# Seven edits at the borders between stages of a one-core, three-layer transformer kernel: loads on two queues, a finer first input tile, tiles moved into other stages

## The chip, the cores and the metric

The kernel runs on one NeuronCore of one Trainium2 chip. The metric is the device time of one execution in microseconds; the time given for a kernel is the median of its runs. One further execution was recorded by the hardware profiler, and all rows below come from that one.

## The reference, cut to what matters

Everything is float32, with 512 tokens of width 1024. A first block (short convolution branch and latent attention with 8 heads, each gated and summed, then a gated FFN and a per-layer embedding) is followed by a second block of two layers (gated linear attention with a memory branch; three-branch sparse attention with a memory branch), each with its FFN.

```python
u = _rmsnorm(h, g_mix_pre[i]);  z = u @ w_in[i]
ya = a_b * _causal_dwconv3(a_c * a_x, conv_a_w[i]);  ya = ya @ w_a_out[i]
ob = _chunk_causal_attention(q_full, k_full, v);     yb = ob @ w_b_out[i]
mixed = jax.nn.sigmoid(gate_a) * ya + jax.nn.sigmoid(gate_b) * yb
h = h + _rmsnorm(mixed @ w_o[i], g_mix_post[i])                  # then the FFN, then e * g
...
kv = (rmsnorm(h, kv_norm) @ w_kv)       # keys and values of three branches, shared
o = rmsnorm(o, out_norm) * jax.nn.silu(g_out)                    # end of gla_mixer
h = h + (concat(main, memory) @ w_out);  h = h + conv_ffn(rmsnorm(h, norm_ffn), ...)
```

A norm's root is not applied before the product: the product runs on the raw rows times the gain, and the root of each token multiplies the result.

## The kernel before

**Layout.** Activations lie feature-major: `h[128, 8, 512]` holds 8 tiles of 128 features by 512 tokens. Each float32 factor of a matmul is split into a high part of TensorE's fast type and the rest (`xhi`, `xlo`, `whi`, `wlo`), and `three` issues three matmuls per piece (high x high, low x high, high x low). A weight piece is 128x128; eight pieces are one unit of 1024 columns.

**Weights.** SyncE loads unit after unit into `wraw` (2 slots), GpSimd splits each into `whi` and `wlo` (4 slots, `RING`; L721 and L723). `loaded`, `w_split` and `w_used` are the semaphores. The first unit is split in two parts (L731, L734), so that `w_first` comes early.

**TensorE's order** is written out by hand. `spread` goes over the 8 input tiles with three output tiles open at once, so that it can start when the first input tile is there; `stationary` makes one output tile after another (8 pieces each), `stationary_loop` the same in a hardware loop, `moving` makes token-major tiles with the input as the stationary operand. Output tiles rotate over the four PSUM banks of `acc`. A tile is opened by waiting on `acc_free`, which VectorE (or ScalarE) raises when it has taken the tile four earlier. `sc` and `pp` are two banks each, for everything else; `pv` is the second of `pp`.

**Start.** SyncE issues the input in four loads of two tiles, with two weight units between them; ScalarE issues all gain columns (`col`) and the constants, waits for the columns and then makes high parts and squares (`ahead`, `square`), VectorE the low parts (`lows`, L1614). Meanwhile TensorE runs `idle(24)`, matmuls on zeros.

**Roots.** `sum_features` (L1025, L1028) sums the squares over features with TensorE, ScalarE takes the root, VectorE the reciprocal (L1587), and `spread_roots` (L1044) spreads it over the partitions; both calls sit between pieces of a tile at a hand-chosen place. VectorE copies the result to `rstd` (L1594), and at the start also makes `rstd2 = rstd * rstd` (L1820), before it takes the first tile (L1829).

**Latent attention.** The eight tiles of `ya @ w_a_out` come just before `attention(plan_a, ...)`, whose rounds pass through `scores` (L1138, TensorE), VectorE (L1728), ScalarE (L2462), GpSimd (L772), and seven rounds later back to TensorE for transposes (L1157) and values (L1175). VectorE multiplies each of the eight tiles into `sg` (L1915) and then enters its rounds.

**Gated linear attention.** Eighteen rounds (`G_ROUNDS`, numbered from 0) of `decays` (TensorE), `raised` (ScalarE's exp, L2648), `decayed` (VectorE, L2080 to L2103), and with a lag of two `products` (TensorE, L1376, L1372) and `placed` (VectorE, L2115, L2118). ScalarE applies Silu to the output gates in two parts (`gates`, L2634): part 1 after round 9, part 2 after the last round. GpSimd multiplies the gates by a gain (L797) and splits the memory branch's output `mo` (L800, L803). Then, for each of the 4 token tiles: `gla_out` (L1434, L1436), ScalarE's squares (L2665), VectorE's `og_norm` (L2152), TensorE's `og_turn` (transposes, L1450), ScalarE's high part (L2678) and VectorE's low part (L2165). Only then comes the output projection, a `spread` in the order `MEM_FIRST`: memory tiles 6 and 7 first.

**Shared keys and values.** `spread` and five `stationary` tiles give keys and the inputs of the compression; two calls of `moving` then give the values of two branches, 256 columns each, eight token-major tiles in all. ScalarE takes the first four (L2701), VectorE the others (L2212, between `lows`), and ScalarE prepares the next product's high parts (`ahead`).

Of the kernel before, what the change touches and what calls it, by code (L numbers as in the profile page):

```python
# [17 lines left out]
P = 128  # L18
S = 512
TT = S // P  # L20
# [30 lines left out]
N_IDLE = 24  # L51
# [14 lines left out]
MEM_FIRST = (6, 7, 0, 1, 2, 3, 4, 5)  # L66
MEM_SECOND = (0, 6, 7, 1, 2, 3, 4, 5)
# [33 lines left out]
def weight_units(a):  # L101
# [76 lines left out]
    for j in (3, 5):  # L178
        u.extend(_pack(_moving(w, j * nk, nk)))
# [18 lines left out]
def _column_layout():  # L198

    at, where = 0, {}  # L200
    for name, n in [("mix_pre", 8), ("q_lat", 3), ("kv_lat", 2), ("mix_post", 8), ("ffn_pre", 8),
# [4 lines left out]
                    ("eps", 1), ("inv", 1), ("quarter", 1), ("halfpi", 1), ("sign", 1), ("valid", 1)]:  # L206
# [5 lines left out]
COL, N_COL = _column_layout()  # L212
ROW = {"bgate": 0, "onorm": GH * GDK, "cb2r": GH * GDK + GDV}
# [182 lines left out]
def build_program(nc, weights, x_t, p_t, mem_t, cols, rws, positions, rel, wgate, consts, chunk, buckets,  # L396
# [148 lines left out]
    def plain(ap):  # L545
# [3 lines left out]
    names = ("in_wn in_wn2 wn_ready lr_raw w_open w_first w_split out_ready out_done w_used w_hi acc_free x_ready acc_ready ss_added rs_ready rt_ready rq_ready rs_taken "  # L549
# [6 lines left out]
             "dm_ready la_raw lah_ready ml_ready me_ready mn_ready mt_ready mc_ready gn_ready o_ready keys_done mv_ready mo_hi mo_ready zeroed fin_ready fin_roots fin_done").split()  # L556
# [128 lines left out]
    def _(sp):  # L685
# [27 lines left out]
    def _(pool):  # L713
# [12 lines left out]
        def split_first():  # L726

            pool.wait_ge(loaded[0], 16)
            pool.sem_inc(sem["w_open"], 1)
            for part, done in ((slice(0, WIDE * P), "w_first"), (slice(WIDE * P, UNIT), "w_split")):  # L730
# [89 lines left out]
    def _(pe):  # L820
# [39 lines left out]
        def spread(x_hi, x_lo, arrivals=None, between=None, order=range(KD)):  # L860
# [8 lines left out]
            for turn, k in enumerate(order):  # L869
# [4 lines left out]
                for m in range(WIDE):  # L874
                    if turn == 0:
                        open_tile(t + m)
# [6 lines left out]
                    three(bank(t + m), whi[:, slot, c:c + P], wlo[:, slot, c:c + P], x_hi[:, k, :],  # L883
                          x_lo[:, k, :], turn == 0, turn == KD - 1, piece % 8 == 0 and un > 0,
                          sem["acc_ready"] if turn == KD - 1 else None)
                    un += piece % 8 == 7
            t += WIDE
# [226 lines left out]

        def attention(plan, s, pts, between=None, meanwhile=None):
# [80 lines left out]
        def feed_forward(squared):  # L1196
# [5 lines left out]
            stationary(xhi, xlo, KD, 1, between=None if squared else {(0, 2): squares, (0, 4): roots})  # L1202
# [7 lines left out]

        idle(N_IDLE)
        pe.wait_ge(sem["in_const"], 16)
        spread(xhi, xlo)
        xs += KD
        stationary(xhi, xlo, KD, 1, between={(0, 2): lambda: sum_features(KD), (0, 4): lambda: spread_roots(rstd)})
# [39 lines left out]
        stationary(p_hi, p_lo, 2, KD, between={(3, 0): lambda: sum_features(KD), (4, 0): lambda: spread_roots(rstd)})  # L1255
# [103 lines left out]
        def products(turn):  # L1359
# [3 lines left out]
            for j in range(2 if part < 4 else 0):  # L1363
# [15 lines left out]
                t += 1  # L1379

# [40 lines left out]
        def gla_out(i):  # L1421

            if i == 0:
                pe.wait_ge(sem["g_ready"], e_done - 2)
                pe.wait_ge(sem["acc_free"], t)
# [36 lines left out]
        pe.wait_ge(sem["mo_ready"], 2)  # L1462
        spread(xhi, xlo, {0: xs + 2 * TT}, order=MEM_FIRST)
# [71 lines left out]
    def _(dve):  # L1535
# [80 lines left out]
        def entry(gain):  # L1616

            nonlocal his
            for k in range(KD - 1):
                residual(k)  # L1620
# [167 lines left out]
        dve.wait_ge(sem["in_col"], 16)  # L1788

# [6 lines left out]
        roots(rstd)  # L1796
# [23 lines left out]
        did(V.tensor_tensor(rstd2[:, :], rstd[:, :], rstd[:, :], ALU.mult))  # L1820
# [92 lines left out]
        for i in range(KD):  # L1913
            dve.wait_ge(sem["sig_ready"], i + 1)
            give(V.tensor_tensor(sg[:, i, :], sg[:, i, :], take(), ALU.mult))  # L1915
        dve.wait_ge(sem["in_chunk"], 16)
        softmaxes(plan_a, s_a, pt_a)
# [256 lines left out]
        entry("nffn1")  # L2174
# [35 lines left out]
        def stream_values(j):  # L2210
            for i in range(TT):
                give(V.tensor_scalar(vn[j][:, i, :], take(P, NG * NDH), rstd_t[:, i:i + 1], None, ALU.mult))  # L2212

# [13 lines left out]
        lows("nmix1", 0, KD // 2)  # L2227
        stream_values(1)
        nw = NG * NCMP

        lows("nmix1", KD // 2, KD)
# [100 lines left out]
    def _(act):  # L2332
# [42 lines left out]
        def highs(gain, then_square=True, after={}):  # L2375

            nonlocal src
            for k in range(KD):
# [8 lines left out]
                n.did(ins, sem["hi_ready"], False)  # L2387
                if then_square:
                    act.wait_ge(sem["act_step"], n.at(sem["act_step"]))
# [98 lines left out]
        load(col[:, :], cols, "in_col")  # L2488
        load(const[:, :], consts, "in_const")
        act.wait_ge(sem["in_col"], 16)  # L2490
        warm(ACT.Sqrt)
        for k in range(KD):
            act.wait_ge(in_x[k // 2], 16)
            ahead("mix_pre", k, k + 1, False)
            square(h[:, k, :], ebank[2:])
# [294 lines left out]
```

## Time and profile before

| | us |
|---|---|
| median of three runs (2084.85 to 2086.1) | 2085.92 |
| the profiled execution's own time | 2086.42 |
| its span in the trace, first to last instruction | 2084.4 |
| TensorE busy / VectorE / ScalarE / GpSimd | 2064.3 / 989.9 / 577.7 / 1274.1 |

The span leaves out about 2 us of the execution's own time, before the first and behind the last instruction. TensorE is idle for 20.1 us of the span. Busy time of matmuls is modelled from their starts, so a busy TensorE is not one at its full rate; what a piece costs is read from the distance of starts.

### The profile page before, as it was taken

Reading aid. Unit: us, or ns where it says so; the run is one execution under the profiler, and the core shown is the slowest. Engines: PE = TensorE matmul, PEld = TensorE weight load, DVE = VectorE, ACT = ScalarE, POOL = GpSimd, SP = SyncE. Lnnn points to the kernel's source line nnn. Section 1 sums busy time; section 2 is a strip of 40 time slices with the busy share of each in tenths; the row PEclk is TensorE's granted clock in tenths of the full one; section 3 lists DMA queues with packets and bytes.
Section 4 is the critical chain, followed back from the end, with each engine's and each line's share of the span. In section 5 each row is a group of like instructions: output and inputs, shape, how many; then the busy total and the mean of one; then the engine's idle time right before and its main releaser. Section 6 shows DMA issues by size and latency. Waiting matters only on the chain.

```text
span 2084.4 us, 30148 instructions
## 1 busy us (share of the span) xinstructions
PE 2064.3 (99%) x10256; PEld 1676.5 (80%) x10256; DVE 989.9 (47%) x1732; ACT 577.7 (28%) x1144; POOL 1274.1 (61%) x846
## 2 busy tenths in 40 slices
PE   9999999999999999999999999999999999999998
PEld 7888768888888887899788888888875488888887
DVE  5452464655551055566355555334367635555311
ACT  3211343422220044323342222000237622222100
POOL 6666537866666668332656666666555566666663
PEclk9999999999999999999999999999999999999999
DMA  5332373323233343211123323334410023323332
GB/s 180 99 90 92 95 94 121 112 91 100 96 100 109 109 139 99 71 62 41 51 94 98 99 93 101 101 110 138 142 41 2 11 91 92 99 94 97 101 104 77
DMA packets 55316, 194.58 MB, mean 93 GB/s; under 512 B 5923, under 2 KB 6243, under 8 KB 54980
## 3 DMA queue, kind: packets, MB, share of 16 engines
q1 hardware_dynamic: 49680, 178.80, 27.0%
q10 hardware_dynamic: 5556, 14.69, 3.2%
q8 instruction: 52, 0.85, 0.2%
q14 instruction: 28, 0.23, 0.0%
HBM read 187.45 MB, written 6.03 MB: 93 GB/s over the span
## 4 chain that ended last, share of the span: by engine, by line
PE 58%; issue 1%; DVE 1%; ACT 0%; POOL 0%; POOLq 0%; DVEq 0%; ACTq 0%
PE acc L852 16%; PE acc L855 16%; PE acc L856 16%; PE acc L1138 2%; PE sc L1157 2%; PE pp L1175 2%; PE acc L1376 1%; PE acc L922 0%; PE pp L1182 0%; DVE s_m L2055 0%; PE acc L1089 0%; PE acc L1298 0%; PE pp L1044 0%; PE sc L1354 0%; PE acc L990 0%
## 5 line engine op out<-in xcount | busy, mean ns | idle before, releaser
L723 POOL TENSOR_TENSOR wlo<-wraw,whi 128x1024 fp32r<-128x1024 f32 x332 | 801.4, 2414 | 27.7
L721 POOL TENSOR_SCALAR whi<-wraw 128x1024 fp32r<-128x1024 f32 x332 | 351.1, 1058 | 639.9 <-PE acc L852 599.8
L852 PE MATMUL acc<-xhi,whi 128*128 128x512 f32 x1768 | 693.7, 392 | 4.2 <-DVE xlo L1650 1.8
L856 PE MATMUL acc<-xlo,whi 128*128 128x512 f32 x1768 | 689.0, 390 | 0.0
L855 PE MATMUL acc<-xhi,wlo 128*128 128x512 f32 x1768 | 688.8, 390 | 0.0
L852 PEld LDWEIGHTS acc<-xhi,whi 128*128 128x128 f32 x1768 | 332.2, 188 | 79.6 <-issue 5.8
L856 PEld LDWEIGHTS acc<-xlo,whi 128*128 128x128 f32 x1768 | 332.1, 188 | 70.0
L855 PEld LDWEIGHTS acc<-xhi,wlo 128*128 128x128 f32 x1768 | 332.4, 188 | 67.8 <-issue 0.2
L856 PE MATMUL acc<-flo,whi 128*128 128x512 f32 x528 | 205.4, 389 | 0.0
L852 PE MATMUL acc<-fhi,whi 128*128 128x512 f32 x528 | 205.4, 389 | 0.0
L855 PE MATMUL acc<-fhi,wlo 128*128 128x512 f32 x528 | 205.4, 389 | 0.0
L1690 DVE TENSOR_TENSOR u<-acc,rstd 128x512 f32<-128x512 f32 x132 | 91.3, 692 | 203.1 <-PE acc L856 184.4
L2440 ACT ACTIVATE sc<-u,col 128x512 f32<-128x512 f32 x132 | 103.3, 783 | 275.4 <-DVEq L373 273.6
L1660 DVE TENSOR_TENSOR h<-h,acc 128x512 f32<-128x512 f32 x32 | 21.9, 686 | 220.9 <-PE acc L856 220.8
L1700 DVE SCALAR_TENSOR_TENSOR sc<-u,col,sc 128x512 f32<-128x512 f32 x132 | 99.7, 755 | 35.1 <-DVE sc L1701 15.6
L856 PEld LDWEIGHTS acc<-flo,whi 128*128 128x128 f32 x528 | 99.1, 188 | 20.7
L855 PEld LDWEIGHTS acc<-fhi,wlo 128*128 128x128 f32 x528 | 99.1, 188 | 20.7
L852 PEld LDWEIGHTS acc<-fhi,whi 128*128 128x128 f32 x528 | 99.1, 188 | 20.4
L1701 DVE SCALAR_TENSOR_TENSOR sc<-u,col,sc 128x512 f32<-128x512 f32 x132 | 99.7, 755 | 19.4 <-DVE sc L1700 5.1
L2356 ACT ACTIVATE pp<-h 128x512 f32<-128x512 f32 x39 | 23.3, 597 | 273.7 <-DVEq L373 226.4
L772 POOL TENSOR_SCALAR s<-s,stat,gt 128x128 f32<-128x128 f32 (+3 forms) x96 | 57.1, 607 | 40.7 <-DVE stat L1737 40.7
L2446 ACT ACTIVATE fhi<-pp 128x512 f32 x66 | 39.6, 600 | 146.1 <-DVE pp L1705 146.1
(390 smaller groups left out, 2454.3 us busy)
## 6 DMA issues: line engine op xcount, KB each, us to landing
wraw<-in_weights SPq DMA_DIRECT2D x333, 512.0 KB, 3.5
distances<-vr ACTq DMA_DIRECT2D x1, 3840.0 KB
toep<-distances ACTq DMA_DIRECT2D x4, 768.0 KB, 10.4
h<-in_x_t SPq DMA_DIRECT2D x4, 512.0 KB, 8.0
mem<-in_mem_t ACTq DMA_DIRECT2D x2, 1024.0 KB, 15.1
w<-in_weights ACTq DMA_DIRECT2D x1, 2048.0 KB, 10.6
out_t<-h SPq DMA_DIRECT2D x8, 256.0 KB, 2.2
dmf<-in_sums ACTq DMA_DIRECT2D x1, 576.0 KB, 6.1
```

What stands on the lines that cost most here:

```text
L721: nc.gpsimd.tensor_scalar(whi[:, j, :], wraw[:, j % RAW, :], 1.0, 1.0, ALU.mult, ALU.mult).then_inc(sem["w_hi"], 1)
L723: nc.gpsimd.tensor_tensor(wlo[:, j, :], wraw[:, j % RAW, :], plain(whi[:, j, :]), ALU.subtract).then_inc(sem["w_split"], 1)
L772: nc.gpsimd.tensor_scalar(p_, p_, r, c["gate"](j, e) if c["gate"] else 1.0, ALU.mult, ALU.mult).then_inc(sem["pn_ready"], 1)
L852: m = nc.tensor.matmul(o, a_hi, b_hi, start=start, stop=False)
L855: nc.tensor.matmul(o, a_lo, b_hi, start=False, stop=False)
L856: m = nc.tensor.matmul(o, a_hi, b_lo, start=False, stop=stop)
L1138: nc.tensor.matmul(acc[:, plan.bank(c["item"] + 2 * j + e), 0:x["n"]], x["q"][0], x["k"], start=True, stop=True).then_inc(sem["sc_ready"], 1)
L1157: m = nc.tensor.transpose(sc[:, e, b * P:(b + 1) * P], s[:, 2 * c["slot"] + e, a:a + P], ident)
L1690: give(V.tensor_tensor(u[:, half, 2:], src, rstd[:, :], ALU.mult))
L1700: did(V.scalar_tensor_tensor(c, u[:, half, 1:S + 1], w[1], c, ALU.mult, ALU.add))
L1701: n.did(V.scalar_tensor_tensor(c, u[:, half, 0:S], w[0], c, ALU.mult, ALU.add), sem["c_ready"])
L2440: n.did(A.activation(conv[half], u[:, half, 2:], ACT.Identity, scale=w2, bias=b), sem["a_ready"])
```

## The change

1. **Loads.** SyncE issues input tiles 0 and 1 each alone, then pairs, then the constants and most of `col`. ScalarE issues the first 9 columns (`mix_pre` and `eps`, moved to the front), the first 384 columns of weight unit 0, the rest of it, and unit 1. `idle` runs 12 matmuls instead of 24.
2. **First root.** `rstd2` is made from the PSUM bank and `rstd`, directly behind the copy.
3. **Root positions.** `spread_roots` moves one piece later at four places: in the first product, in the first FFN's, in the embedding's and in the shared keys'.
4. **Latent attention.** The eighth tile of `ya @ w_a_out` leaves `stationary` and is made in `pv`, one piece (`branch_part`) behind each of the attention's rounds 0 to 3; VectorE takes it at its step 5.
5. **Memory values.** ScalarE's `memory_values` moves from behind the square of tile 0 to between the high part and the square of tile 1.
6. **Gated linear attention.** `gates(2, ...)` runs behind round 14. `gla_out(0)` waits head by head instead of for all. Three of the 24 pieces of the output projection's `spread` (`MEM_BEGUN`) are done before the last `og_turn`; two of its output tiles lie in `sc` instead of `acc`.
7. **Values.** One call of `moving` with 512 columns replaces two with 256; ScalarE takes all, between `ahead` of tile 6 and of tile 7.

```diff
-N_IDLE = 24
+N_IDLE = 12
+MEM_BEGUN, MEM_BANKS = ((0, 0), (0, 1), (1, 0)), 2
...
-        for j in range(4):
+        sp.dma_start(h[:, 0, :], x_t[:, 0, :]).then_inc(sem["in_first_x"], 16)
+        sp.dma_start(h[:, 1, :], x_t[:, 1, :]).then_inc(in_x[0], 16)
+        for j in range(1, 4):
             sp.dma_start(h[:, 2 * j:2 * j + 2, :], x_t[:, 2 * j:2 * j + 2, :]).then_inc(in_x[j], 16)
-            if j < RAW:
-                load(j, j)
+        sp.dma_start(const[:, :], consts).then_inc(sem["in_const"], 16)
+        sp.dma_start(col[:, N_SOON:], cols[:, N_SOON:]).then_inc(sem["in_col"], 16)
...
+        def branch_part(k):
+            if k == 0:
+                pe.wait_ge(sem["rs_taken"], bc)
+            slot, c = (un - 1) % RING, (KC_ + k) * P
+            three(pv[:, :], whi[:, slot, c:c + P], wlo[:, slot, c:c + P], yhi[:, k, :], ylo[:, k, :], k == 0, k == KC_ - 1,
+                  done=sem["ya_ready"] if k == KC_ - 1 else None)
...
-            stationary(xhi, xlo, KD, 1, between=None if squared else {(0, 2): squares, (0, 4): roots})
+            stationary(xhi, xlo, KD, 1, between=None if squared else {(0, 2): squares, (0, 5): roots})
...
-        stationary(xhi, xlo, KD, 1, between={(0, 2): lambda: sum_features(KD), (0, 4): lambda: spread_roots(rstd)})
+        stationary(xhi, xlo, KD, 1, between={(0, 2): lambda: sum_features(KD), (0, 5): lambda: spread_roots(rstd)})
...
-        stationary(yhi, ylo, KC_, KD)
+        stationary(yhi, ylo, KC_, KD - 1)
...
-        attention(plan_a, s_a, pt_a)
+        attention(plan_a, s_a, pt_a, {TT + V_LAG - 1: lambda: pe.wait_ge(sem["ya_taken"], 1)},
+                  {g: lambda g=g: branch_part(g) for g in range(KC_)})
...
             for hd in range(GH):
                 vcols = slice(hd * GDV, (hd + 1) * GDV)
+                if i == 0:
+                    pe.wait_ge(sem["acc_free"], mark["placed", hd])
...
+        def memory_pieces():
+            pe.wait_ge(sem["w_split"], un + 1)
+            pe.wait_ge(sem["og_ready"], TT - 1)
+            for turn, m in MEM_BEGUN:
+                k, c = MEM_FIRST[turn], (turn * WIDE + m) * P
+                three(sc[:, m, :], whi[:, un % RING, c:c + P], wlo[:, un % RING, c:c + P], xhi[:, k, :], xlo[:, k, :],
+                      turn == 0, False, turn == 0 and m == 0)
...
         for i in range(TT):
+            if i == TT - 1:
+                pe.wait_ge(sem["mo_ready"], 2)
+                memory_pieces()
             og_turn(i)
...
-                                             (0, 2): lambda: spread_roots(rstd)})
+                                             (0, 3): lambda: spread_roots(rstd)})
...
-        moving(xhi, xlo, KD, NG * NDH)
-        moving(xhi, xlo, KD, NG * NDH, release=True)
+        moving(xhi, xlo, KD, 2 * NG * NDH, release=True)
...
-        roots(rstd)
+        invert(rstd)
+        dve.wait_ge(sem["rs_ready"], rs)
+        did(V.tensor_copy(rstd[:, :], pv))
+        n.did(V.tensor_tensor(rstd2[:, :], pv, rstd[:, :], ALU.mult), sem["rs_taken"])
+        dve.wait_ge(sem["in_col"], 16)
...
+        load(col[:, 0:N_SOON], cols[:, 0:N_SOON], "in_soon")
+        soon = WIDE * P
+        load(wraw[:, 0, 0:soon], weights[0, :, 0:soon], "in_first_w")
+        act.dma_start(wraw[:, 0, soon:UNIT], weights[0, :, soon:UNIT]).then_inc(loaded[0], 16)
+        for j in range(1, RAW):
+            act.dma_start(wraw[:, j, :], weights[j]).then_inc(loaded[j], 16)
+        act.wait_ge(sem["in_soon"], 16)
...
-        highs("ffn_pre", after={0: lambda: memory_values(0)})
+        highs("ffn_pre", between={1: lambda: memory_values(0)})
...
                 gates(1, 0, S)
-        gates(2, S, GH * GDV)
+            if turn == 14:
+                gates(2, S, GH * GDV)
...
-        ahead("nmix1", 0, KD)
+        ahead("nmix1", 0, KD - 1)
+        act.wait_ge(sem["keys_done"], 1)
+        for i in range(TT):
...
+        ahead("nmix1", KD - 1, KD)
```

## Rows read from the trace of the kernel before

**Rows 1.** TensorE's waits over the whole span: us in total, times, longest us.

```profile
PE acc L1450 <- DVE o_g L2152: 3.0, 2, 2.3
PE acc L852 <- DVE xlo L1650: 1.8, 2, 0.9
PE acc L852 <- DVE tmp L1829: 1.6, 1, 1.6
...
PE acc L1138 <- DVE sg L1915: 0.5, 1, 0.5
PE acc L1138 <- DVE stat L1728: 0.4, 1, 0.4
```

**Rows 2.** TensorE's L852, 512 columns: count, ns min/median/max, first and last start.

```profile
L852 PE MATMUL acc<-xhi,whi x287: 389/389/390, 1100.0 to 1294.5; 128*128 128x512 f32 x144
```

**Rows 3.** The same line where it makes values, 256 columns.

```profile
L852 PE MATMUL acc<-whi,xhi x64: 277/283/333, 1461.0 to 1483.7; 128*128 128x256 f32 x64
```

**Rows 4.** Stretches: length, TensorE busy (records), granted clock, DMA share, GB/s.

```profile
1.07:5.95 4.88, 4.88 (x23) 1.00 0.81 244
...
1009.47:1012.88 3.41, 3.41 (x10) 0.50 0.00 0
```

**Rows 5.** Timeline of the start: start, us, instruction, idle before and its releaser.

```profile
0.75 0.40 ACTq L2341 DMA_DIRECT2D col<-in_cols  x1
...
6.41 0.20 ACT L2348 ACTIVATE spare<-col 128x1 f32<-128x1 f32 x1 [3.44 <-DMA col<-in_cols]
...
7.99 0.51 POOL L731 TENSOR_SCALAR whi<-wraw 128x384 fp32r<-128x384 f32 x1 [7.54 <-DMA wraw<-in_weights]
8.09 0.69 DVE L1614 TENSOR_TENSOR xlo<-sc,xhi 128x512 fp32r<-128x512 f32 x1 [7.07 <-ACT xhi L2373]
...
9.73 0.47 PE L852 MATMUL acc<-xhi,whi 128*128 128x512 f32 x1 [0.72 <-POOL wlo L734]
```

**Rows 6.** Timeline of the first root and of GpSimd beside it.

```profile
29.93 1.16 PE L1044 MATMUL pp<-rstd,const 128*128 128x128 f32 x8
...
31.13 0.69 DVE L1594 COPY rstd<-pp 128x512 f32<-128x512 f32 x1 [1.25 <-PE pp L1044]
31.62 2.39 POOL L723 TENSOR_TENSOR wlo<-wraw,whi 128x1024 fp32r<-128x1024 f32 x1
...
31.98 2.58 DVE L1820 TENSOR_TENSOR rstd<-rstd 128x512 f32<-128x512 f32 x1
```

**Rows 7.** Timeline of the entry to the first FFN.

```profile
373.87 0.75 DVE L1640 SCALAR_TENSOR_TENSOR sc<-y_o,col,pp 128x512 f32<-128x512 f32 x1 [0.89 <-DVEq L373]
...
375.26 0.74 DVE L1650 SCALAR_TENSOR_TENSOR xlo<-sc,col,xhi 128x512 fp32r<-128x512 f32 x1
```

**Rows 8.** Timeline of the last rounds and the end of gated linear attention.

```profile
982.02 1.25 ACT L2648 ACTIVATE sc<-sc 96x512 f32<-96x512 f32 x2 [1.86 <-PE sc L1355]
...
984.89 1.06 ACT L2648 ACTIVATE pp<-pp 96x512 f32<-96x512 f32 x2 [1.62 <-PE pp L1355]
...
989.90 1.28 ACT L2634 ACT_TABLE_LOAD   x1
991.20 1.06 ACT L2634 ACTIVATE gg<-gg 128x1024 f32<-128x1024 f32 x1
993.75 1.54 PE L1434 MATMUL sc<-vg,at__115 128*128 128x192 f32 x8 [1.22 <-DVE at__115 L2115]
...
1008.36 0.88 PE L1450 MATMUL acc<-const,o_g 128*128 128x128 f32 x6 [2.33 <-DVE o_g L2152]
1010.70 0.42 DVE L2165 TENSOR_TENSOR xlo<-acc,xhi 128x256 fp32r<-128x256 f32 x1 [0.23 <-DVE xlo L2165]
1014.82 0.40 PE L852 MATMUL acc<-xhi,whi 128*128 128x512 f32 x1
```

**Rows 9.** Timeline of the shared keys' first output tiles.

```profile
1438.23 0.69 DVE L2201 TENSOR_TENSOR z<-acc,rstd 64x511 f32<-64x511 f32 x1
1439.20 0.39 PE L852 MATMUL acc<-xhi,whi 128*128 128x512 f32 x1
```

More of the change, by code:

```diff
@@ L726, in split_first @@
         def split_first():
-            pool.wait_ge(loaded[0], 16)
             pool.sem_inc(sem["w_open"], 1)
-            for part, done in ((slice(0, WIDE * P), "w_first"), (slice(WIDE * P, UNIT), "w_split")):
+            for part, done, come in ((slice(0, WIDE * P), "w_first", sem["in_first_w"]),
+                                     (slice(WIDE * P, UNIT), "w_split", loaded[0])):
+                pool.wait_ge(come, 16)
                 nc.gpsimd.tensor_scalar(whi[:, 0, part], wraw[:, 0, part], 1.0, 1.0, ALU.mult, ALU.mult)\
@@ L858, in three, with spread @@
                 m.then_inc(done, 1)
-        def spread(x_hi, x_lo, arrivals=None, between=None, order=range(KD)):
+        def spread(x_hi, x_lo, arrivals=None, between=None, order=range(KD), begun=(), apart=0):
             nonlocal t, un
@@ L874, in spread @@
                 for m in range(WIDE):
-                    if turn == 0:
-                        open_tile(t + m)
+                    if (turn, m) in begun:
+                        continue
+                    if turn == 0 and m >= apart:
+                        open_tile(t + m - apart)
                     piece = turn * WIDE + m
@@ L1254, in _ @@
         xs += 2
-        stationary(p_hi, p_lo, 2, KD, between={(3, 0): lambda: sum_features(KD), (4, 0): lambda: spread_roots(rstd)})
+        stationary(p_hi, p_lo, 2, KD, between={(3, 0): lambda: sum_features(KD), (4, 1): lambda: spread_roots(rstd)})
         mark["ple"] = t
@@ L1461, in _ @@
         assert un == U_MEMORY
-        pe.wait_ge(sem["mo_ready"], 2)
-        spread(xhi, xlo, {0: xs + 2 * TT}, order=MEM_FIRST)
+        spread(xhi, xlo, {0: xs + 2 * TT}, order=MEM_FIRST, begun=MEM_BEGUN, apart=MEM_BANKS)
         xs += 2 * TT
@@ L1912, in _, with last_branch @@
         n.tell(sem["qkv_ready"])
-        for i in range(KD):
+        for i in range(KD - 1):
             dve.wait_ge(sem["sig_ready"], i + 1)
             give(V.tensor_tensor(sg[:, i, :], sg[:, i, :], take(), ALU.mult))
+        def last_branch():
+            dve.wait_ge(sem["sig_ready"], KD)
+            dve.wait_ge(sem["ya_ready"], 1)
+            n.did(V.tensor_tensor(sg[:, KD - 1, :], sg[:, KD - 1, :], pv, ALU.mult), sem["ya_taken"], False)
         dve.wait_ge(sem["in_chunk"], 16)
-        softmaxes(plan_a, s_a, pt_a)
+        softmaxes(plan_a, s_a, pt_a, {KC_ + 1: last_branch})
         t0 = t
@@ L2173, in _ @@
             og_out(i)
-        entry("nffn1")
+        entry("nffn1", MEM_BANKS)
         feed_forward("ffn1")
@@ L2373, in ahead, with highs @@
                 n.did(A.activation(xhi[:, k, :], h[:, k, :], ACT.Identity, scale=C(gain, k)), sem["hi_ready"], False)
-        def highs(gain, then_square=True, after={}):
+        def highs(gain, then_square=True, after={}, between={}):
             nonlocal src
@@ L2387, in highs @@
                 n.did(ins, sem["hi_ready"], False)
+                made = n.at(sem["act_step"])
+                if k in between:
+                    between[k]()
                 if then_square:
-                    act.wait_ge(sem["act_step"], n.at(sem["act_step"]))
+                    act.wait_ge(sem["act_step"], made)
                     square(h[:, k, :])
@@ L2605, in _ @@
         warm(ACT.Sqrt)
-        highs("nmix0", after={0: lambda: memory_values(1)})
+        highs("nmix0", between={1: lambda: memory_values(1)})
         root(rstd, D, tokens=rstd_t[:, :])
@@ L2695, in _ @@
         root(rstd, D, tokens=rstd_t[:, :])
-        act.wait_ge(sem["keys_done"], 1)
-        for i in range(TT):
-            tile = mark["vs"] + i
-            act.wait_ge(sem["acc_ready"], tile + 1)
-            n.did(A.activation(vn[0][:, i, :], acc[:, tile % 4, 0:NG * NDH], ACT.Identity, scale=rstd_t[:, i:i + 1]),
-                  sem["acc_free"], False)
         act.wait_ge(sem["z_done"], 1)
@@ L2711, in _ @@
                               .rearrange("h (p n) -> p h n", n=width)[:, :, 0:S]).then_inc(sem["in_toep"], 16)
-        ahead("nmix1", 0, KD)
+        ahead("nmix1", 0, KD - 1)
+        act.wait_ge(sem["keys_done"], 1)
+        for i in range(TT):
+            tile = mark["vs"] + i
+            act.wait_ge(sem["acc_ready"], tile + 1)
+            for j in range(2):
+                ins = A.activation(vn[j][:, i, :], acc[:, tile % 4, j * NG * NDH:(j + 1) * NG * NDH], ACT.Identity,
+                                   scale=rstd_t[:, i:i + 1])
+                if j == 0:
+                    n.did(ins, sem["act_step"], False)
+                else:
+                    n.did(ins, sem["acc_free"], False)
+        ahead("nmix1", KD - 1, KD)
         nw = NG * NCMP
```

45 lines of the change are left out of this document (20 added, 25 removed).

## The prediction

> **What bounds the kernel.** I read the page's busy shares first, then TensorE's waits, then the distances of its starts. TensorE is busy for 2064.3 of 2084.4 us, so time goes away only where its idle stretches close or its own instructions cost less. Its waits are few [rows 1]: 3.0 us before the transposes of the gated layer, 1.8 for the low parts of two FFN or mixer inputs, 1.6 for the first product's first tile, 0.5 and 0.4 at the start of latent attention. Idle time before the first real matmul is hidden, since matmuls on zeros fill it: that matmul starts at 9.73 [rows 5]. One stretch of 3.41 us runs at a granted clock of 0.50, 1.2 of 2.4 GHz [rows 4]. In steady work a piece of three matmuls takes (1294.5 - 1100.0) / 286 = 0.680 us [rows 2].
>
> **Start (edits 1).** ScalarE could begin only when `col` had come, at 6.41 [rows 5]. From 6.41 to the end of the first low part, 8.09 + 0.69 = 8.78, are 2.37 us, and 0.1 to the matmul's start; the weights' way from 7.99 to the matmul takes 1.74. After the change ScalarE issues five loads, of 0.40 each or somewhat more, then loads its table (1.28, rows 8) and is free at about 0.75 + 2.5 + 1.3 = 4.6. Input tile 0 has 256 KB instead of 512; its time to landing was under 5.7 us for the double size, and lies between half of that and all. I take a landing by 4.6, as nothing but 450 KB stands ahead of it and of the first weights and 244 GB/s flowed on average up to 5.95 [rows 4]. So the first real matmul comes at 4.6 + 2.4 = 7.0, if the weights are there by 5.3. That is 2.7 earlier; bounds 1.2 (landing at 6.1) and 3.0. The 28 pieces up to the first root take 28 x 0.680 = 19.0 of the 20.2 us between 9.73 and 29.93 [rows 5, 6]; the other 1.2 are the sums, the roots and waiting for the first unit's second part. With the split begun 3 us earlier I count 0.3 of it back (bounds 0 and 0.6). The order behind it (constants and most of `col` before unit 2) costs nothing: before, too, all of the input, both units, `col` and the constants were asked for ahead of unit 2, and unit 2 is needed only after 16 pieces, at 17.9. **Sum: 3.0.**
>
> The twelve matmuls on zeros that are left end at about 6.0: 23 records took the first 4.88 us [rows 4], and 24 are needed. They go at half the later pace, and the clock rises at about 5.95. One microsecond without work follows. I take it that the clock stays up; if not, see the rivals.
>
> **First root (edits 2, 3).** `rstd2` took 2.58 us, while a product with one operand in PSUM or a copy from it takes 0.69 [rows 6]. The new form reads PSUM: 1.9 saved on VectorE's way to the first tile, for which TensorE waited 1.6. One piece later for `spread_roots` costs this way 0.68, less about 0.1 that TensorE no longer waits for the reciprocal. **Net 1.3**, and 0.4 to 0.5 of waiting stay.
> L1820 ran beside GpSimd's L723, which held from 31.62 to 34.01, and ended 0.55 behind it. The Trainium skill (SBUF — State Buffer, "Who interferes with whom") says that a VectorE instruction with two SBUF inputs is blocked by a GpSimd one that reads SBUF, and one with at most one SBUF input is not. By this rule the trace agrees and 1.3 holds; if the slowness lay in the product itself, the step would lose 0.6.
>
> **The other three roots (edit 3).** For the shared keys VectorE ends its fourth product on the first tile at 1438.23 + 0.69 = 1438.92, and TensorE opens the tile that needs this at 1439.20 [rows 9]: 0.28 of slack. The shift is 0.57, so a new wait of about 0.4 comes and 0.1 is won at the root: **-0.4**. In the first FFN and in the embedding I take 0 (bounds -0.4 and +0.2 together): at most one piece, 0.68, is shifted, over work that lies beside other pieces.
>
> **Latent attention (edit 4).** Four pieces, 2.7 us of TensorE, are moved, not removed. They now stand in rounds 0 to 3, where TensorE waited 0.5 for VectorE's take of the eighth tile and 0.4 for its scores of round 3 [rows 1]; by the starts these two gaps are some 0.3 longer. Behind a branch piece of 0.68 both are covered. VectorE's take, 0.69, lies at its step 5, when ScalarE's exps are what is late. **1.1**, bounds 0.4 and 1.3.
>
> **Memory values (edit 5).** The wait is real (0.9 of the 1.8 in rows 1), but the order on VectorE decides: `memory_out(0)` waits for ScalarE's values, which wait for TensorE's last memory tile; then come tile 2's products, starting at 373.87, and only then tile 1's low part, at 375.26 [rows 7]. ScalarE's earlier high part of tile 1 does not move that. **0.**
>
> **Gated layer (edit 6).** `gates(2)` behind round 14: ScalarE is free at 982.02 + 1.25 = 983.27; table, Silu and table back are 1.28 + 1.06 + 1.28 = 3.6, so round 15's exp starts at 986.9 instead of 984.89, 2.0 later [rows 8]. TensorE waited until 993.75 for VectorE's last placement, which comes 2.0 later with it. Of these 2.0 us about 1.3 come back: heads 0 and 1 of `gla_out(0)` no longer wait for it, and ScalarE has no Silu and table load left. ScalarE's four squares then end 0.7 later than before, and so does all up to the last `og_turn`: 1008.36 + 0.7 = 1009.1. In front of it TensorE had been idle for 2.33; the three pieces, 2.04, fill it. Behind it stand 3 pieces instead of 6: 1009.1 + 0.6 + 2.04 = 1011.8. The last low part ends at 1011.12 + 0.7 = 1011.8. So input tile 0's pieces start at 1011.9 instead of 1014.82 [rows 8]. **2.9.** In it are 1.7 from the stretch at half clock [rows 4], which began 1.1 us after the longest idle stretch ended; that one is closed now. `mo` is ready in time, as the gates, which come before it on GpSimd, start earlier.
> The Trainium skill (ScalarE: Activation LUTs, "What ACT_TABLE_LOAD costs") adds to the load's 1.28 a drain of about 1.38 for each switch. The row shows none: the load ends at 991.18 and Silu starts at 991.20.
>
> **Values (edit 7).** 64 pieces at (1483.7 - 1461.0) / 63 = 0.360 are 23.1 [rows 3]; 32 at 0.680 are 21.8. **1.3**; down to 0.8 if ScalarE's eight takes, 0.4 each, behind the high part of tile 6 free a bank late.
>
> **Sum:** 3.0 + 1.3 - 0.4 + 1.1 + 2.9 + 1.3 = 9.2. The profiled execution's own time was 2086.4, so 2077.2; it lies 0.5 above the median of the runs, so I expect a median of 2076.8.
>
> **Rivals.**
> (a) Half clock. The trace shows it for the first 4.88 us of work and again for 3.41 us after idle stretches; the change halves the matmuls on zeros and leaves new idle stretches (1 us before 7.0, some 1.6 us at round 17, where TensorE waits for round 15). One such stretch costs 3.41 x 0.5 = 1.7: 2078.5. Against it: waits of 1.6 at 33.7 left the clock up. Chance 0.20.
> (b) The gates' delay passes on in full, 2.0 instead of 0.7: 2078.1. For it: VectorE has no slack there. Chance 0.12.
> (c) A change of table holds ScalarE for as long again as its load, 1.28 more each: round 15 comes 2.6 later still, and 0.3 of the 2.9 is left: 2079.4. The start of Silu 0.02 behind its load speaks against it [rows 8]. Chance 0.04. The drain of the Trainium skill, above, is this case, with 2.8 in place of 2.6.
> (d) The first loads land no earlier than 6.1, as bytes asked for later go beside them: 1.5 less, 2078.3. Chance 0.12.
> (e) Everything lands better, or attention and values give their upper bounds: 2075.2. Chance 0.06.
> (f) It does not do what it says: the pieces in attention push the rounds behind them, the values' bank comes late and the start lands late together with (a) and (b): within 0.2% of before, above 2081.7. Chance 0.04.
> (g) Slower. The mechanism is the clock at the start: a real matmul of 512 columns takes 0.227, at half clock 0.43. To eat 9.2 and 4.2 more, 66 matmuls would have to run so, 28 us from the first on: 2090 and more. Dense work over such a time has no such row. Chance 0.03.
> The forecast has 0.39, with a range of its own from 2075.8 to 2077.8.
>
> **Numbers.** Differences under 0.2%, 4.2 us, count as no change. Faster holds (a) to (e) and the forecast, 0.93; same 0.04; slower 0.03. The range takes (a) to (d) in and part of (e): 2075.0 to 2079.8.
>
> **What would show it.** First L852 at 7.0 and `rstd2` at about 0.7; a wait under 0.5 before L1829's tile, a new one of 0.4 in the shared keys; no wait at the first scores; the low part of tile 1 in the FFN's entry still late by about 1; round 15's exp near 2 us later against round 14, input tile 0's pieces 2.9 earlier against it, at full clock; 32 value pieces in 21.8. The prediction is wrong if the clock drops in a new place or if the loads land after 5.5.

## The result, and the profile after

The changed kernel took **2082.66 us** in the median of 20 executions (2078.34 to 2086.57), the kernel before, run beside it, 2085.81 (2084.53 to 2087.60). The ratio is 0.9982, 95% interval [0.9976, 0.9988]: 3.2 us faster where 9.0 were forecast, outside the range of 2075.0 to 2079.8, and under the 0.2% that the prediction set as the least change that counts. The changed kernel's executions lie 8 us apart, and their time goes with the mean granted clock of the execution: the four at 0.999 took 2078.34 to 2078.95, the six at 0.996 or below 2082.3 to 2086.57. The profiled execution took 2081.69 (span 2079.7, clock 0.998), 4.7 less than before's 2086.4.

TensorE's waits, in the form of [rows 1]:

```profile
PE acc L858 <- POOL wlo L740: 2.9, 2, 1.7
PE acc L858 <- DVE xlo L1683: 2.1, 2, 1.2
PE pp L1371 <- DVE f L2144: 1.6, 1, 1.6
...
PE acc L1469 <- DVE o_g L2193: 0.8, 2, 0.5
...
PE acc L858 <- DVE tmp L1864: 0.4, 1, 0.4
...
PE acc L858 <- DVE z L2242: 0.3, 1, 0.3
```

The 3.0 us ahead of the layer's transposes are down to 0.8, the wait at the first root from 1.6 to 0.4, and the two at the start of latent attention are gone. Two are new: 1.6 at L1371, the decays of the last round, and 2.9 at the start. The stretches by clock, as in [rows 4]:

```profile
4.89:987.93 983.04, 974.38 (x5005) 808.77 (x5005) 484.77 (x813) 286.73 (x528) 610.76 (x382) 1.00 0.34 100
987.93:994.76 6.83, 6.83 (x35) 6.15 (x35) 3.89 (x8) 1.83 (x4) 4.98 (x5) 0.50 0.00 0
994.76:2076.78 1082.02, 1076.09 (x5084) 851.67 (x5082) 496.94 (x907) 290.61 (x617) 658.96 (x456) 1.00 0.28 88
```

The 3.41 us at a granted clock of 0.50 behind the end of the layer are gone; in their place 6.83 us at 0.50 stand earlier, behind the new wait at round 17. ScalarE and TensorE there, as in [rows 8]:

```profile
978.38 1.25 ACT L2690 ACTIVATE sc<-sc 96x512 f32<-96x512 f32 x2 [1.86 <-PE sc L1372]
979.64 1.28 ACT L2676 ACT_TABLE_LOAD   x1
980.94 1.06 ACT L2676 ACTIVATE gg<-gg 128x1024 f32<-128x1024 f32 x1
982.01 1.28 ACT L2690 ACT_TABLE_LOAD   x1
983.31 1.06 ACT L2690 ACTIVATE pp<-pp 96x512 f32<-96x512 f32 x2
...
985.94 0.30 PE L1371 MATMUL pp<-dm,lahi 128*96 128x128 f32 x1 [1.65 <-DVE f L2144]
...
1008.23 0.88 PE L1469 MATMUL acc<-const,o_g 128*128 128x128 f32 x6 [0.26 <-DVE o_g L2193]
...
1011.11 0.50 PE L858 MATMUL sc<-xhi,whi 128*128 128x512 f32 x1
```

Round 15's exp starts 4.93 behind round 14's, before it was 2.87: 2.06 late, as forecast. Input tile 0's pieces start at 1011.11 instead of 1014.82, but TensorE had entered the layer 3.66 earlier already: the layer gives 0.05. The start, as in [rows 5]:

```profile
4.88 0.69 ACT L2406 ACTIVATE sc<-h,col 128x512 f32<-128x512 f32 x1
5.75 0.51 POOL L737 TENSOR_SCALAR whi<-wraw 128x384 fp32r<-128x384 f32 x1 [5.29 <-DMA wraw<-in_weights]
6.34 1.00 POOL L740 TENSOR_TENSOR wlo<-wraw,whi 128x384 fp32r<-128x384 f32 x1
7.48 0.47 PE L858 MATMUL acc<-xhi,whi 128*128 128x512 f32 x1 [1.66 <-POOL wlo L740]
8.51 0.73 POOL L737 TENSOR_SCALAR whi<-wraw 128x640 fp32r<-128x640 f32 x1 [1.17 <-DMA wraw<-in_weights]
9.32 1.54 POOL L740 TENSOR_TENSOR wlo<-wraw,whi 128x640 fp32r<-128x640 f32 x1
11.00 0.47 PE L858 MATMUL acc<-xhi,whi 128*128 128x512 f32 x1 [1.19 <-POOL wlo L740]
```

The first real matmul comes 2.25 earlier, at 7.48. But after three pieces TensorE waits 1.19 for the second part of unit 0, for which GpSimd itself had waited until 8.51, for its load. The fourth piece starts at 11.00 instead of 12.09. Ahead of the first sum over features only 0.8 are left of the 2.25. The first root, the shared keys and the values (minimum, median and maximum in ns), as in [rows 6, 9, 3]:

```profile
30.80 0.69 DVE L1829 COPY rstd<-pp 128x512 f32<-128x512 f32 x1 [1.70 <-PE pp L1052]
31.08 2.39 POOL L728 TENSOR_TENSOR wlo<-wraw,whi 128x1024 fp32r<-128x1024 f32 x1
31.53 0.69 DVE L1830 TENSOR_TENSOR rstd<-pp,rstd 128x512 f32<-128x512 f32 x1
```

```profile
1435.76 0.50 PE L858 MATMUL acc<-xhi,whi 128*128 128x512 f32 x1 [0.30 <-DVE z L2242]
```

```profile
L858 PE MATMUL acc<-whi,xhi x32: 389/389/390, 1457.7 to 1478.8; 128*128 128x512 f32 x32
```

The second product on `rstd` takes 0.69 beside GpSimd, the wait in the shared keys is there with 0.3, and the 32 value pieces take 21.1 + 0.7 = 21.8.

### The profile page after: what moved, and what is told of

Its sections match the earlier page's. It is cut to its first block, busy times and chain, and to the rows that moved or that the text cites. A ratio compares the mean times of both kernels' runs of the same rounds, so it can differ in the third digit from the quotient of the medians.

```text
span 2079.7 us, 29908 instructions
## 1 busy us (share of the span) xinstructions
PE 2061.1 (99%) x10136; PEld 1670.4 (80%) x10136; DVE 985.8 (47%) x1728; ACT 580.7 (28%) x1149; POOL 1274.9 (61%) x846
## 4 chain that ended last, share of the span: by engine, by line
PE 58%; issue 1%; DVE 1%; ACT 1%; POOL 0%; POOLq 0%; DVEq 0%; ACTq 0%
PE acc L858 16%; PE acc L862 16%; PE acc L861 16%; PE acc L1154 2%; PE sc L1173 2%; PE pp L1191 2%; PE acc L1393 1%; PE acc L930 0%; PE pp L1198 0%; DVE s_m L2096 0%; PE acc L1097 0%; PE acc L1315 0%; PE pp L1371 0%; PE pp L1372 0%; PE pp L1052 0%
## 5 line engine op out<-in xcount | busy, mean ns | idle before, releaser
L728 POOL TENSOR_TENSOR wlo<-wraw,whi 128x1024 fp32r<-128x1024 f32 x332 | 801.5, 2414 | 27.7
```

The costliest lines, as they stand in the source:

```text
L728: nc.gpsimd.tensor_tensor(wlo[:, j, :], wraw[:, j % RAW, :], plain(whi[:, j, :]), ALU.subtract).then_inc(sem["w_split"], 1)
```

## The experiments

They ran in four groups, each beside the kernel before. That kernel's median lay between 2084.55 and 2086.81 from group to group, so medians compare well within a group only; between groups the ratio to before, or the records, must bear a difference out. Theory G (the gates) says that the gates' second part behind round 14 delays the last rounds, that this opens the idle stretch of 1.65 us, and that half clock follows it. Its rivals are theory S, that the half clock comes from the start's gaps, and theory T, plain waits without any half clock.

**First group: which part loses.**

```
e1  changed kernel:  -  if turn == 14:
                     -      gates(2, S, GH * GDV)
                     +  gates(2, S, GH * GDV)      # behind the loop
e2  changed kernel:  N_IDLE = 12 -> 24
e3  both
e4  kernel before:   gates(2, ...) behind round 14, nothing else
```

e1. 

> The changed kernel with one line taken back: the gates' second part stands behind the last round again. Theory G (the gates): behind round 14 they put rounds 15 to 17 later by 1.9 us and open an idle stretch of 1.8 us on TensorE, after which 6.8 us run at half clock, in other executions perhaps more. Then this kernel gains 1.9 and about 1.6 on the changed one: 2079.2 or less in the median, its executions agree within 2 us, and no half clock stands at 985 to 995. Theory S (the start): the stretches at half clock that make the changed kernel's executions spread over 8 us come from the first 12 us, with half as many matmuls on zeros and two gaps around the first products. Then the median falls by at most 2 and the spread stays. Theory T (plain terms only): exactly 1.9 less, 2080.8.

e2. 

> The changed kernel with 24 matmuls on zeros ahead of the first product instead of 12, nothing else. Theory S: they close the gap of one microsecond before the first product, the clock is up when it starts, and the spread goes away; median 2079 to 2080, since in the profiled execution the clock had risen by 4.9 anyway. Theory G: the 24 end at about 8.7 to 9, later than the first product could start (7.5), so the kernel is 1.0 to 1.4 later at the first product, of which up to 1.2 are hidden by the wait for unit 0's second part; median 2082.7 to 2084, spread as before.

e3. 

> The changed kernel with both taken back: gates behind the last round, 24 matmuls on zeros. Theory G: as with the gates alone taken back or up to 1.2 slower, 2079 to 2080.5. Theory S: only here and in the kernel with 24 matmuls does the spread vanish, and this one is the fastest of the four, about 2077.

e4. 

> The kernel before with one edit: the gates' second part behind round 14. Theory G: rounds 15 to 17 come 1.9 later, an idle stretch of 1.8 us opens at round 17 and half clock follows it; the kernel before has no shorter end of the layer to give it back, so it is 2 to 5 us slower than before, 2088 to 2090, and its executions spread. Theory of the prediction (1.3 of the 2.0 come back): 2086.0 to 2086.7, within 0.7 of before.

| | median us | range | ratio to before [95%] |
|---|---|---|---|
| before | 2085.27 | 2082.75 to 2087.87 | |
| e1 gates at the end | 2077.03 | 2076.64 to 2077.54 | 0.9960 [0.9947, 0.9974] |
| e2 24 matmuls on zeros | 2080.40 | 2078.14 to 2083.79 | 0.9978 [0.9967, 0.9988] |
| e3 both | 2076.90 | 2076.75 to 2077.28 | 0.9961 [0.9947, 0.9974] |
| e4 gates alone, on before | 2092.06 | 2087.70 to 2094.69 | 1.0035 [1.0022, 1.0049] |

One line taken back gives 5.6 us against the changed kernel's 2082.66, which was measured apart (5.1 if each is set against its own before), and takes the spread from 8 us to 0.9. The number of matmuls on zeros does not (e3 against e1: 0.1), and the executions of e2 at clock 0.999 take 2078.1 to 2079.0, those at 0.996 and 0.997 up to 2083.8. In e2's record 13.65 us at half clock follow the same wait, with 24 matmuls on zeros ahead. So theory S falls for this kernel and theory G stands, though its numbers missed three times: e2 was expected at 2082.7 to 2084 and took 2080.40, as four of its eight executions kept the clock; e3 was expected at 2079 or more and took 2076.90; e4, expected 2 to 5 us slower, is 6.8 slower. In e1's record one stretch at full clock reaches from the start to the last 4.3 us:

```profile
6.27:2071.33 2065.06, 2053.28 (x10114) 1662.44 (x10112) 985.01 (x1727) 576.45 (x1144) 1274.58 (x842) 1.00 0.31 93
```

**Second group: delay and clock apart, another place, and the start.**

```
e5  changed kernel:  +  if turn == 12:
                     +      warm(ACT.Silu)         # table ahead of the wait
                     +      gates(2, S, GH * GDV)
e6  e1, loads:  SP:  h0, rest of unit 0, h1, h2-3, unit 1, h4-5, h6-7
                ACT: few columns, first part of unit 0
e7  changed kernel, in decays(turn), last turn, ahead of its wait:
      pe.wait_ge(sem["acc_free"], t - 2)
      for _ in range(14):
          nc.tensor.matmul(acc[0:GDK, (t - 3) % 4, 0:2 * P], lahi[:, 0, 0:GDK],
                           dm[:, 0:2, :]..., start=True, stop=True)
e8  kernel before with the start edits (edit 1) alone
```

e5. 

> The changed kernel with the gates' second part behind round 12 instead of 14, and Silu's table loaded ahead of the wait for the gates. Between rounds 12 and 13 ScalarE is idle for 7.4 us in the changed kernel, the gates are there at 973.8, 1.7 us ahead of round 13's exp. Theory G (it is the delay of the last rounds that opens the stretch on TensorE): 1.06 of Silu and 1.28 for exp's table end at 976.2, 0.75 later than round 13's exp began; TensorE's gap at round 17 stays under 0.3, no half clock at 985 to 995, executions within 2 us, median 2076.5 to 2077.5, as with the gates at the end. Rival (gates anywhere between the rounds put TensorE off by their own length): 2079 or more, with a wide spread.

e6. 

> The changed kernel with the gates at the end, and another order of the first loads: unit 0's rest right behind input tile 0 on SyncE's queue, unit 1 behind input tiles 2 and 3. Theory R (the start's gain is set by the rest of unit 0, which landed at 8.43, behind input tiles): the rest lands at 6.5 or before, the second split ends at about 9.7 instead of 11.0 to 11.3, the wait of 1.2 to 1.4 before the fourth piece closes, and the kernel gains 1.0 to 1.6 on the one with the gates at the end: 2075.5 to 2076.0. Rival (the first three pieces or ScalarE's input tiles set the pace): within 0.3 of 2077.0.

e7. 

> The changed kernel, gates behind round 14 as they are, with 14 matmuls of 256 columns on data of the rounds, into a free bank, ahead of TensorE's wait of 1.8 us at the last round; what they write is overwritten. They are 14 times 0.112, 1.6 us of work in the idle stretch. Theory G (half clock follows the idle stretch): the delay of 1.9 stays, the half clock at 985 to 1000 is gone from the record and the executions agree within 2 us: 2078.5 to 2079.5. Rival (the loss is the delay of the rounds itself, and the half clock comes from something later, such as the short transposes): the spread stays, and the median is 2082.5 or more.

e8. 

> The kernel before with the start edits alone: order and split of the first loads, the few columns ahead, 12 matmuls on zeros. The roots and all else as before. Prediction: 3.0 faster. Theory R (the fourth piece waits for the second part of unit 0's split in both): 0.8, the first sum over features at 27.2 instead of 27.97, whatever the first matmul gains (2.2). Against a before of 2085.3 that is 2084.5 and not 2082.3.

| | median us | range | ratio to before [95%] |
|---|---|---|---|
| before | 2086.02 | 2083.93 to 2087.79 | |
| e5 gates behind round 12 | 2077.21 | 2077.04 to 2077.71 | 0.9960 [0.9946, 0.9974] |
| e6 loads in another order | 2076.23 | 2075.69 to 2077.35 | 0.9954 [0.9941, 0.9968] |
| e7 idle stretch filled | 2078.61 | 2078.53 to 2078.88 | 0.9966 [0.9954, 0.9978] |
| e8 start alone, on before | 2084.75 | 2081.81 to 2085.87 | 0.9994 [0.9985, 1.0003] |

e7 decides. The changed kernel with the delay as it was, and work of no use in the idle stretch, is 4.05 faster than without (2082.66, measured apart; 4.3 if each is set against its own before) and its executions agree within 0.4 us. In its record no half clock stands between 6.6 and 2075.0, and the 14 matmuls lie where the idle stretch was:

```profile
983.99 1.78 PE L1362 MATMUL acc<-dm,lahi 128*96 128x256 f32 x14
985.80 0.30 PE L1376 MATMUL pp<-dm,lahi 128*96 128x128 f32 x1
```

So of the 5.6 between the changed kernel and e1, some 1.6 are the delay (2078.61 - 2077.03) and some 4.05 the clock. The two medians of the delay are of two groups, but their records agree with them: from the layer's first decays to the next sum over features e7 takes 1.67 more than e1, and within the group e7 is 1.4 above e5. e5 shows a place between the rounds that delays little: round 17 waits 0.4 (under 0.3 was expected) and no half clock follows; it only equals e1.

e6 closes the wait for unit 0's rest: GpSimd goes from the first part to the second without waiting. Its 2076.23 lies between the two expectations (2075.5 to 2076.0, and 2076.7 or more), and its record shows why: the start's gap can bring half clock too. The first part came at 6.25, the 12 matmuls on zeros ended at 5.6, and after 2.38 us idle half clock fell on the first real matmuls:

```profile
4.44:7.85 3.41, 1.17 (x10) 0.97 (x9) 0.69 (x1) 2.73 (x6) 1.51 (x3) 1.00 1.03 389
7.85:11.27 3.42, 3.28 (x8) 2.63 (x9) 2.26 (x4) 3.35 (x6) 3.26 (x3) 0.50 1.02 396
```

```profile
7.81 0.73 POOL L741 TENSOR_SCALAR whi<-wraw 128x640 fp32r<-128x640 f32 x1
7.99 0.77 PE L862 MATMUL acc<-xhi,whi 128*128 128x512 f32 x1 [2.38 <-POOL wlo L744]
```

e8 is 1.3 faster than before in the medians, and its interval reaches from 3.1 faster to 0.6 slower: it tells 0.8 from 3.0 badly. Its record does better: the first sum over features comes 1.2 earlier, and the wait at the first root is 1.9 instead of 1.6, which leaves 0.8 at the first tile that VectorE takes.

**Third group: the best version, and the same stretches in the kernel before.**

```
e9   e6 with N_IDLE = 18, and in the shared keys (0, 3): spread_roots -> (0, 2)
e12  e9 with the gates as in e5
e10  e4 with the 14 matmuls of e7
e11  kernel before, ahead of the last og_turn, once og_ready is TT - 1:
       12 x nc.tensor.matmul(sc[:, 0, 0:GDV], at_[:, 0, 0:P], vg[:, 0, 0:GDV], ...)
```

e9. 

> The kernel with the other order of the first loads and the gates at the end, with 18 matmuls on zeros instead of 12 (in that kernel the clock fell to half from 7.85 to 11.27, behind 2.5 us without work) and the shared keys' root two pieces in again instead of three. Theory: no half clock at the start, 1.7 at most won in the executions that had it, 0 in the others, so 2075.7; the new wait of 0.46 in the shared keys goes away, 0.3 to 0.4 won after the piece's shift: 2075.2 to 2075.6, executions within 1 us. Rival (18 matmuls end later than the first product could start): 2075.8 to 2076.2.

e12. 

> The same with the gates' second part behind round 12 and Silu's table ahead of the wait. Expected as for the two kernels that differ in this alone (2077.03 and 2077.21): 0.57 of waiting comes at round 17, 0.36 goes at the end of the layer: the same within 0.3. If the wait of 0.97 at the end of the layer were the one that sets the time, 0.4 faster.

e10. 

> The kernel before with the gates' second part behind round 14 (alone that gave 2092.06, 2087.7 to 2094.7) and the same 14 matmuls of 256 columns in TensorE's idle stretch of 1.8 us at the last round. Theory G (half clock follows the idle stretches): what is left is the delay of 1.6 to 1.9: 2086.9 to 2087.8, spread as in the kernel before, since its stretch of 2.3 us at the end of the layer is still open. Rival (the 6.8 come from the order of the layer's end, not from this stretch): above 2090.

e11. 

> The kernel before with 12 matmuls of 192 columns on data of the layer, into a bank that is free there, in its idle stretch of 2.33 us ahead of the layer's last transposes; 12 times 0.163 are 2.0 us. Theory G: the half clock of 3.41 us at 1009.5 is gone, 1.7 faster than before in the executions that had it and no slower in any: 2083.7 to 2084.3, and executions closer together than the 4 to 5 us of before. Rival (that stretch at half clock came from something else): as before, 2085.4 or more.

| | median us | range | ratio to before [95%] |
|---|---|---|---|
| before | 2084.55 | 2083.04 to 2089.23 | |
| e9 | 2075.49 | 2075.07 to 2075.74 | 0.9956 [0.9943, 0.9970] |
| e12 | 2075.64 | 2075.56 to 2076.75 | 0.9959 [0.9946, 0.9973] |
| e10 | 2088.26 | 2085.18 to 2090.16 | 1.0014 [1.0005, 1.0023] |
| e11 | 2084.39 | 2084.09 to 2088.30 | 1.0001 [0.9992, 1.0010] |

e9 is 9.1 under before. Whether it beats e6 the medians do not show, as their ratios to before are 0.9956 and 0.9954. The records do: its span is 2074.0 against e6's 2075.4. GpSimd has the first part at 5.44, the real matmuls follow the zeros without a gap, no half clock falls on them, and the first sum over features comes at 26.27 instead of 27.39; the root one piece earlier in the shared keys gives 0.3. e12 equals e9, as expected. e10 was expected at 2086.9 to 2087.8 and is 3.7 slower than before: its record has half clock in two other places, both behind idle stretches that the kernel before has too (1.6 to 2 us at the first root, 2.3 us at the end of the layer):

```profile
36.01:39.42 3.41, 3.41 (x9) 2.63 (x10) 3.08 (x5) 0.69 (x1) 2.66 (x2) 0.50 0.35 135
39.42:1012.22 972.80, 963.90 (x4993) 802.33 (x4991) 480.06 (x820) 282.83 (x546) 588.19 (x369) 1.00 0.33 94
1012.22:1015.64 3.42, 3.35 (x11) 2.97 (x12) 2.15 (x5) 0.96 (x3) 1.10 (x2) 0.50 0.00 0
```

e11 missed: each of its 12 matmuls goes as two records, so that they took 3.9 us, not 2.0, and put the transposes 1.4 late.

```profile
1004.06 4.07 PE L1461 MATMUL sc<-vg,at__115 128*128 128x192 f32 x24
```

e11's record also shows a second source of spread, which is not the clock. It has no half clock between 6.4 and 2078.3, yet its layer takes as long as before's within 0.2, the delay against the clock; its span is 2.0 shorter all the same, and 1.8 of that come from the first root, where TensorE does not wait at all:

```profile
32.08 0.69 DVE L1824 TENSOR_TENSOR rstd<-rstd 128x512 f32<-128x512 f32 x1
32.11 2.93 POOL L723 TENSOR_TENSOR wlo<-wraw,whi 128x1024 fp32r<-128x1024 f32 x1
...
33.78 0.40 PE L852 MATMUL acc<-xhi,whi 128*128 128x512 f32 x1
```

This is the product that is L1820 in the kernel before. Here it began 0.03 ahead of GpSimd's and took 0.69, while GpSimd's took 2.93; in before's record it began 0.36 behind GpSimd's and took 2.58, while GpSimd's took 2.39 [rows 6]. So some executions of the kernel before, and of e4, e8, e10, e11, e13 and e14, which keep this product, can be 1.8 us shorter with no change of the clock. In the changed kernel the product has one of its inputs in PSUM.

**Fourth group: the filler at its right size.** e13 is e11 with 6 matmuls; e14 is e10 with these 6 as well.

e13. 

> The kernel before with 6 matmuls of 192 columns in its idle stretch of 2.33 us ahead of the layer's last transposes, instead of the 12 that took 3.9 us and put the transposes 1.3 later (2084.39, eight of eleven executions between 2084.1 and 2084.6). Theory G: the same without the 1.3: most executions at 2083.0 to 2083.4, as the quickest of before, median 1.2 to 2 under before's. Rival (the stretch has no part in the clock): as before, with its spread of 3 us or more.

e14. 

> The kernel before with the gates' second part behind round 14, the idle stretch at the last round filled with 14 matmuls as in the run that gave 2088.26, and the stretch ahead of the last transposes filled with 6. Theory G: what is left over the kernel before with that stretch filled is the delay, 1.6 to 1.9: 2084.8 to 2085.3, and most executions within 1 us. Rival (the gates there cost more than their delay for another reason than the clock): 2087 or more.

| | median us | range | ratio to before [95%] |
|---|---|---|---|
| before | 2086.81 | 2084.59 to 2090.22 | |
| e13 before, one stretch filled | 2084.95 | 2082.66 to 2087.43 | 0.9990 [0.9981, 0.9999] |
| e14 gates moved, two filled | 2086.91 | 2084.64 to 2088.79 | 0.9998 [0.9989, 1.0007] |

e13 gains 1.9, within the expected 1.2 to 2 in the median, but not in the spread: in its record the half clock has gone to another place, behind the idle stretch of 1.2 us ahead of L1434:

```profile
994.22:997.63 3.41, 3.41 (x12) 3.41 (x12) 0.00 (x0) 1.69 (x8) 3.41 (x3) 0.50 0.02 5
```

e14 is 2.0 slower than e13, but with spreads of 4 to 5 us that alone shows little, and its 2086.91 lies by the rival's 2087 and not at the 2084.8 to 2085.3 expected. Its record (2086.95) has no half clock between 4.5 and 2083.2; what it has is the long wait at the first root, 1.8. Without that wait it would be at about 2085.1, an estimate from e11's record, and three of its eleven executions lie at 2084.64 to 2085.02. Two records settle the delay without any filler. In e4's and in e8's the clock stayed up through the whole layer, and from its first decays to the next sum over features e4 takes 159.36 (903.96 to 1063.32) and e8 157.38 (902.93 to 1060.31): the gates' move alone costs 1.98. Before takes 158.82 with its 3.41 us at half clock, which therefore cost about 1.4 there and not 1.7. So 2.0 of e4's 6.8 are the delay. That the other 4.8 are half clock is not shown by a record, since e4's one record is its quickest execution (2087.70, clock 0.999); the other four took 2091.3 to 2094.7 at 0.995 and 0.996.

## Why the prediction was wrong

**Start (forecast 3.0, measured 0.8).** This step failed in one term. The first matmul came at 7.48 instead of 7.0, 2.25 earlier instead of 2.7, because GpSimd had the first part of the weights at 5.75 and not at 5.3. The mis-sized term is the 0.3 that I counted back for unit 0's second part: it became about -1.5. I took the split of the second part as begun 3 us earlier like the first. But the change makes two loads of one, and the second landed only for 8.51 (before, the whole unit was there at 7.99). At the fourth piece the gain is down to 1.1 (11.00 against 12.09), at the first sum over features to 0.8. e9, with the rest right behind input tile 0 and no gap behind the zeros, has that sum at 26.27 and so gains 1.7.

**First root (net 1.3, measured 1.4).** Right, with 0.69 for the second product and 0.37 of waiting left. By the rule of the Trainium skill (SBUF — State Buffer, "Who interferes with whom") a VectorE instruction with one SBUF input is not blocked by GpSimd's; the trace agrees: L1830 reads PSUM and SBUF and takes 0.69 beside L728, where L1820 with two SBUF inputs took 2.58 [rows 6]. e11's record rules out that the slowness lies in the product itself, as there it took 0.69. The 1.4 holds against a record with the long wait; in executions of the kernel before without it there was nothing of this kind to win.

**Attention (1.1, measured 1.3).** Right: TensorE is 2.20 earlier at the first scores once the four moved pieces (2.72) are taken off, and 3.49 earlier at the first transposes. **Memory values (0, measured 0.2 in all up to the layer).** Right; the low part of tile 1 is still late by about 1. **Shared keys and values (-0.4 + 1.3, measured 1.0 together).** Right.

**Gated layer (2.9, measured 0.05 in the record).** Here the larger error lies. One step of it that failed is "of these 2.0 us about 1.3 come back". They don't: from the first decays to the last TensorE loses 1.90 of its lead of 3.66, e7 against e1 puts the lasting loss at 1.6, and e4 against e8 at 2.0. Rival (b), that the delay passes on in full, at 0.12, came true for the most part. The 1.3 that heads 0 and 1 win is real, but is not a way to pay for the delay: with the gates at the end e1 has it too (its first L1453 has 1.3 more lead than its last decays). Without the delay the layer gives 4.4 in e1's record, against 3.6 by my sum without its 0.7; with the delay but the clock up it gives 2.7 in e7's. So the delay was 0.9 too small and the end of the layer 0.8 too small, and these two errors cancel by luck: at full clock the layer would have given what was forecast. The part that does not cancel is rival (a), half clock again. I named the place, the idle time at round 17, and gave it 0.20 with a price of 1.7 for one stretch of 3.41 us. In the record half clock lasted 6.83 us, in e2's 13.65, and in the median it cost 4.05 us (changed kernel against e7). The argument against it, that a wait of 1.6 at 33.7 had left the clock up, was one execution of the kernel before; e10's record shows half clock right behind the idle stretch at that place, 1.88 long there. That the first 4.88 us of work ran at half clock, as (a) has it, is read from the pace of the records (23 in 4.88 us, then 27 in 3.06); the granted clock of that row is printed as 1.00 [rows 4]. That the clock stays up past an idle stretch once does not say that it does so in every execution.

**The sum.** From the forecast of 2076.8: 2.2 lost at the start, 0.2 in the layer, 0.6 won in the other terms together, which makes 2078.6. The four quickest executions (2078.34 to 2078.95) and e7 (2078.61) stand there. Half clock adds 4.05 to the median. The rivals were priced singly and (a) with one short stretch, so the range ended at 2079.8. It holds the four executions that kept the clock even with the start's error. Without that error the median would have been about 2080.5, still outside: it is the clock that puts it there.

**Table load.** The Trainium skill (ScalarE: Activation LUTs, "What ACT_TABLE_LOAD costs") adds about 1.38 us of drain to each load. The row after shows none either: the load from 979.64 ends at 980.92 and Silu starts at 980.94; rival (c) falls.

**Open.** Why half clock lasts 6.83 us in one record and 13.65 in another behind the same wait, and why e4's record has none behind it, was not tried. The first root's stretch in the kernel before was not filled. That it is followed by half clock rests on e10's record alone, and that it can be missing altogether on e11's; how often either happens is not known.

## What to carry to other kernels

Before you insert work into a chain that paces TensorE, work out the idle stretch that it opens there, and price that stretch twice: its length, and the half clock that may follow, in several executions and not from one record. A kernel whose executions spread while its mean granted clock varies may have such a stretch; filling it with matmuls of no use is a quick test, if the filler is no longer than the stretch, and finding another place for the inserted work was the cure here. A spread at a steady mean clock has another source, as the first root's product shows. When one load is cut in two to start early, follow the second half as closely as the first.

## What was not expected of the hardware

Idle stretches of 1.65 us (round 17) and of 1.2 us (ahead of L1434 in e13) were followed by half clock in some records and not in others: e4's has the first, before's the second, both at full clock. In the changed kernel the mean granted clock tells it at the third decimal: 0.999 went with 2078.3 to 2079.0, and 0.996 or below with 2082.3 to 2086.6. It does not tell all: executions of e14 at 0.999 took 2084.6 to 2088.8, and one product on VectorE took 0.69 or 2.58 us by whether it began just ahead of a GpSimd product or just behind it.
